# RWKV projections of a hybrid encoder layer as token chunks between the attention's steps, kept in DRAM until their head pair needs them

## The chip, the core and the metric

One core of a Trainium2 chip runs the whole program. TensorE (PE) multiplies, VectorE (DVE) and ScalarE (ACT) do elementwise work, GpSimd (POOL) does a little of it and issues some transfers, SyncE (SP) issues the weight transfers. Each engine works its own list of instructions in program order and waits on semaphores. The metric is the device time of one execution in microseconds.

## The reference, cut to what matters

Two layers are computed for 1024 prompt tokens and 32 sample tokens, which the kernel holds side by side as T = 1056 columns. In each layer one input projection feeds two groups of heads:

```python
P = h @ w_in                                   # h: normed tokens, 1024 wide
q, ka, va = rope(P[:, :512]), rope(P[:, 512:640]), P[:, 640:768]
pr = P[:, 768:]                                # r | k | v (512 each) | decay, iclr, gate lora (288)
attn = swa_banded(q, ka, va, sink)             # window of 128, chunks of 64; sample: with a cache
ps = pr + (previous_token(pr) - pr) * mu       # token shift
# rwkv: decay from tanh(xw) @ w2, a from xa @ a2, gate from sigmoid(xg) @ g2, delta rule along the
# tokens for each of 8 heads, group norm, bonus, gate
out = concatenate([attn, rw]) @ w_out
```

Cross-attention to 256 memory tokens and a SwiGLU network follow.

## The kernel before, in words

Tiles hold features on the 128 partitions and tokens along the row. A weight block of 128 output columns (1024 x 128, 512 KB) is loaded into one of two slots of WRAW, copied by ACT to WH in a rounded format (`split`), and DVE forms the rest WL = WRAW - WH (`lo`), after which the slot may be loaded again. The activations are split in the same way into HH and HL. A product is then three matmuls (WH·HH, WL·HH, WH·HL) for each of 8 pieces of the inner dimension. The tokens are cut in CH = 3 chunks of 352, each with its own PSUM bank, so one block is 3 chunks of 24 matmuls.

The part of a layer that the change touches runs in this order:

1. Ten input blocks: q (4), k (2), v (1), and the three lora blocks TWA, SG1, SG2. ACT copies each chunk from PSUM (`evac`). The lora blocks go to a buffer PRAW that is one token wider than T, and `shifted` on DVE forms the shifted rows, two subtractions and two multiply-adds, and `kept` saves the last columns. Then ACT applies tanh and sigmoid. PRAW lies over the space of the cosine and sine tables (R2, rows 6 and 7), so these are loaded behind the last lora block (`cos_free`).
2. Attention: a step of 128 queries (`tile`) for each of 8 token tiles, a last half step, and a part for the 32 sample tokens with the cache. PE's order in a step is `swapped` (rotary's half swap), for each group g of 4 heads `by_key` (transposes of the probabilities of the step before) and `scores`, then `weighted` for both groups, then `values`. DVE does `normalised(0)`, `rotary`, `normalised(1)`, `masked(0)`, `masked(1)`; ACT does the PSUM copies and `exps`. A barrier of ACT, DVE, PE and POOL ends this stage.
3. RWKV, four times (`Fori` over PAIRS, two heads each). A prologue projects r, k and v of the pair (`dense8`), shifts them (`row`), forms decay, key norm and bonus, and scales. Then `UNITS + 1` units of the delta rule, state output, and a group norm follow. "til_ready" is the semaphore that DVE gives when all inputs of the units stand ready.

No planner or table sets the order: it is the order in which the code of each engine is written. The names below are those of the code; in profile rows R stands for the tiles R1 and R2, WK for a new one.

Of the kernel before, what the change touches and what calls it, by code (L numbers as in the profile page):

```python
# [22 lines left out]
F32 = mybir.dt.float32  # L23
# [88 lines left out]
def build(nc, io, ctx):  # L112
    def sb(name, shape, dt=F32):
# [4 lines left out]
    HH, HL = sb("HH", [P, DB, T], F32R), sb("HL", [P, DB, T], F32R)  # L118
    GH, GL = sb("GH", [P, 2, T], F32R), sb("GL", [P, 2, T], F32R)
# [9 lines left out]
    AUX = sb("AUX", [P, 1088])  # L129
    PS = ctx.enter_context(nc.psum_tensor("PS", [P, 8 * 512], F32))  # L130

    x_spill = nc.dram_tensor("x_spill", [P, DB, T], F32, kind="Internal").ap()
    mix_dram = nc.dram_tensor("mix_dram", [P, DB, T], F32, kind="Internal").ap()
    mem_dram = nc.dram_tensor("mem_dram", [P, DB, MEM], F32, kind="Internal").ap()
# [44 lines left out]
    PRAW = r2flat[:, 6 * T:6 * T + T + 2]  # L179
# [65 lines left out]
    LW = AUX[:, 384:768]  # L245
# [14 lines left out]
    MEMT = r2flat[:, 2 * T:2 * T + DB * MEM].rearrange("p (b t) -> p b t", b=DB)  # L260

# [9 lines left out]
    def _(e):  # L271
# [26 lines left out]
        with e.Fori(0, DEPTH) as l:  # L298
# [14 lines left out]
            w8(1, io["w_in"], l, R0 + 3 * R_WIDTH)  # L313
            w8(0, io["w_in"], l, R0 + 3 * R_WIDTH + P)
            weight(1, w_block(io["w_in"], l, R0 + 3 * R_WIDTH + 2 * P, 32),
                   view=lambda d: d.rearrange("p (k n) -> p k n", k=DB)[:, :, 0:32])
            with e.Fori(0, PAIRS) as j:
                w8(0, io["w_in"], l, j * P + R0)

                e.wait_ge(S("w_free1"), 1)  # L320
                e.sem_inc(S("w_free1"), -1)
                lw = WRAW[:, 1, :]
                parts = ((lw[0:64, 0:P], io["rwkv_w2"][bass.ds(l, 1)]), (lw[64:128, 0:P], io["rwkv_a2"][bass.ds(l, 1)]),
                         (lw[:, P:2 * P], io["rwkv_g2"][bass.ds(l, 1), 0:P, :]),
                         (lw[0:32, 2 * P:3 * P], io["rwkv_g2"][bass.ds(l, 1), P:LORA_G, :]))
                for n, (dst, src) in enumerate(parts):
                    e.dma_start(dst, src.rearrange("a r n -> (a r) n")[:, bass.ds(j * P, P)]).then_inc(S("lw_part" if n < 3 else "w_full1"), 16)
                    if n == 2:
                        e.wait_ge(S("lw_part"), 48)
                        e.sem_inc(S("lw_part"), -48)  # L330
                for b in range(1, 3):
                    w8(b - 1, io["w_in"], l, j * P + R0 + b * R_WIDTH)
            stream(io["w_out"], l, 4)
# [27 lines left out]
    def _(e):  # L361
# [26 lines left out]
        with e.Fori(0, DEPTH) as l:  # L388
# [32 lines left out]
            e.wait_ge(S("cos_free"), 1)  # L421
            e.sem_inc(S("cos_free"), -1)
# [20 lines left out]

            rotary(P, 0)
# [118 lines left out]
    def _(e):  # L563
# [89 lines left out]
        with e.Fori(0, DEPTH) as l:  # L653
# [18 lines left out]
            for n in range(8):  # L672
                dense8(n % 2, 3 * (n % 2), "dense_psum")
            e.wait_ge(S("cos_pe"), 1)
# [24 lines left out]
            def values(n):  # L699
                e.wait_ge(S("vst_ready"), 1)  # L700
                e.sem_inc(S("vst_ready"), -1)
                transposes([(VST[:, 0:n], 0)], 7, "v_psum")
# [32 lines left out]
            def tile(i, last):  # L735

                if not last:
                    swapped(i, P)
                for g in range(2):
                    by_key(g, P, both)  # L740
                    if not last:
                        scores(g, P, both)
                for g in range(2):
                    weighted(g, P, both)
                if not last:
                    values(P)

            swapped(0, P)
            scores(0, P, both)
            scores(1, P, both)  # L750
            values(P)
            with e.Fori(0, TILES - 1) as i:
                tile(i * P + P, False)
            tile(None, True)
# [5 lines left out]
            cached = [(0, DEC_SEQ, 0), (1, P, DEC_SEQ)]  # L760
            swapped(SEQ, DEC_SEQ)
            values(DEC_SEQ)
            for g in range(2):
                scores(g, DEC_SEQ, cached)
                by_key(g, DEC_SEQ, cached)
                weighted(g, DEC_SEQ, cached)
# [164 lines left out]
            with e.Fori(0, PAIRS) as j:  # L931
                dense8(0, 0, "dense_psum")
                e.wait_ge(S("lw_ready"), 1)
                e.sem_inc(S("lw_ready"), -1)
# [10 lines left out]
                dense8(0, 0, "dense_psum")  # L945
                dense8(1, 3, "dense_psum", chunks=(0, 1))
# [5 lines left out]
                dense8(1, 3, "dense_psum", chunks=(2,), first=False)  # L952
# [175 lines left out]
    def _(e):  # L1128
# [90 lines left out]
        with e.Fori(0, DEPTH) as l:  # L1219
# [34 lines left out]
            def raw(m=P):  # L1254
                def dst(c):
                    if c < CH - 1:
                        return [(PRAW[0:m, 1 + c * CW:1 + (c + 1) * CW], 0, CW)]
                    w = SEQ - c * CW
                    return [(PRAW[0:m, 1 + c * CW:1 + SEQ], 0, w), (PRAW[0:m, SEQ + 2:T + 2], w, CW)]
                return dst  # L1260

            for n, (s, m) in enumerate(((1, P), (0, P), (1, 32))):
                e.wait_ge(S("praw_free"), 1)
                e.sem_inc(S("praw_free"), -1)
                evac(s, raw(m), m=m)
                give(e, "praw_ready")
            e.wait_ge(S("lora_ready"), 1)
            e.sem_inc(S("lora_ready"), -1)
            e.activation(TWA[0:64, :], TWA[0:64, :], ACT.Tanh).then_inc(S("act_done"), 1)
            e.wait_ge(S("act_done"), 1)  # L1270
            e.sem_inc(S("act_done"), -1)
            e.activation(SG1, SG1, ACT.Sigmoid).then_inc(S("act_done"), 1)
            e.wait_ge(S("act_done"), 1)
            e.sem_inc(S("act_done"), -1)
            e.activation(SG2[0:32, :], SG2[0:32, :], ACT.Sigmoid).then_inc(S("act_done"), 1)
            e.wait_ge(S("act_done"), 1)
            e.sem_inc(S("act_done"), -1)
# [14 lines left out]
            def values(n, slot):  # L1292
                e.wait_ge(S("v_psum"), 1)
                e.sem_inc(S("v_psum"), -1)
                copy(VT[0:n, slot, :], PS[0:n, 3584:3584 + P]).then_inc(S("act_done"), 1)
                e.wait_ge(S("act_done"), 1)
                e.sem_inc(S("act_done"), -1)
                give(e, "bank7")
# [37 lines left out]
            def tile(i, slot, last):  # L1336

                if not last:
                    value_stage(i, P)
                for g in range(2):  # L1340
                    by_key(g, P, (P, P))
                for g in range(2):
                    if not last:
# [1027 lines left out]
```

## Time and profile before

| | |
|---|---|
| median of 3 runs | 5038.05 us (5037.1 to 5039.85) |
| the profiled execution | 5030.11 us, its span 5028.5 us |
| PE busy | 3913.9 us, 78% of the span |
| DVE busy | 1932.6 us, 38% |
| ACT busy | 1427.0 us, 28% |
| POOL busy | 336.3 us, 7% |
| mean granted TensorE clock | 0.846 of full speed |

The profile's times count from the span's start. PE is busiest by far, but its share is a mean over stages with different limits. Layer 0 has its attention from 261.0 to 481.2 us and its first RWKV pair from there on; layer 1 has its attention from 2733.2 to 2953.3 us. In the timeline rows the first number is the start, the second the duration, and the bracket at the end tells how long the engine had been idle before and which queue line ended that.

### The profile page before, as it was taken

To read this page: it belongs to the slowest core of one execution; us is meant where nothing else is said; L and a number is where in the kernel's file an instruction comes from. 1 tells how busy PE (TensorE), PEld (TensorE's weight loads), DVE (VectorE), ACT (ScalarE), POOL (GpSimd) and SP (SyncE) were. 2 spreads that over 40 slices of the span, in tenths; PEclk is the share of its full clock that TensorE was granted. 3 is DMA by queue.
4 is the path that set the end of the run, shared out by engine and by line. 5 is a ranking of instruction groups with operands and counts; after the bars stand their busy time and mean duration, and the time that the engine had idled before them with its cause. 6 is when DMAs were issued, how large, how long until landed. Compare 5 with 4: busy or idle time off the path is not lost. (4 is left out here: it accounts for less than half of the span.)

```text
span 5028.5 us, 90738 instructions
## 1 busy us (share of the span) xinstructions
PE 3913.9 (78%) x32444; PEld 3592.6 (71%) x32444; DVE 1932.6 (38%) x3243; ACT 1427.0 (28%) x2837; POOL 336.3 (7%) x470
## 2 busy tenths in 40 slices
PE   4976677776676799999658767776767668999995
PEld 3955666666665699999657556665557567999994
DVE  3243443443243433333442533434432425333334
ACT  3233232331234311112242331332323343111113
POOL 0010111111000000000000101112110000000000
PEclk7967877887788899999878777877778888999997
DMA  4100000000210011111121000000002100111111
GB/s 165 32 19 15 11 20 3 20 24 2 99 34 17 26 47 46 46 42 50 33 94 34 13 20 3 20 17 6 23 11 103 34 17 26 42 50 46 46 46 47
DMA packets 211172, 182.19 MB, mean 36 GB/s; under 512 B 17524, under 2 KB 194884, under 8 KB 210080
## 3 DMA queue, kind: packets, MB, share of 16 engines
q1 hardware_dynamic: 199392, 128.60, 8.6%
q0 software_dynamic: 11456, 49.32, 2.5%
q8 instruction: 198, 3.24, 0.3%
q14 instruction: 126, 1.03, 0.1%
HBM read 152.23 MB, written 25.65 MB: 35 GB/s over the span
## 5 line engine op out<-in xcount | busy, mean ns | idle before, releaser
L583 PE MATMUL PS<-HH,WH 128*128 128x352 f32 (+1 forms) x3680 | 1205.3, 328 | 89.8 <-PEq L567 89.8
L583 PE MATMUL PS<-HH,WL 128*128 128x352 f32 (+1 forms) x3680 | 1190.0, 323 | 0.0
L583 PE MATMUL PS<-HL,WH 128*128 128x352 f32 (+1 forms) x3680 | 1188.4, 323 | 0.0
L583 PEld LDWEIGHTS PS<-HH,WH 128*128 128x128 f32 x3680 | 704.1, 191 | 109.2 <-issue 106.0
L583 PEld LDWEIGHTS PS<-HH,WL 128*128 128x128 f32 x3680 | 705.4, 192 | 0.8
L583 PEld LDWEIGHTS PS<-HL,WH 128*128 128x128 f32 x3680 | 702.9, 191 | 0.0
L1130 ACT COPY R<-PS 128x128 f32<-128x128 f32 (+9 forms) x843 | 291.1, 349 | 1316.3 <-ACTq L1143 577.4
L1708 DVE TENSOR_TENSOR WL<-WRAW,WH 128x1024 fp32r<-128x1024 f32 x226 | 293.2, 1297 | 867.3 <-DVEq L1707 867.3
L1130 ACT CAST WH<-WRAW 128x1024 fp32r<-128x1024 f32 x234 | 245.5, 1049 | 611.6 <-ACTq L1135 611.6
L574 PE MATMUL PS<-CST,R 128*128 128x128 f32 (+3 forms) x944 | 174.4, 347 | 273.1 <-PEq L567 273.0
L574 PEld LDWEIGHTS PS<-CST,R 128*128 128x128 f32 (+3 forms) x944 | 142.0, 180 | 306.5 <-issue 302.6
L1098 PE MATMUL PS<-GH,WH 128*128 128x352 f32 x1056 | 339.6, 322 | 0.0
L1098 PE MATMUL PS<-GH,WL 128*128 128x352 f32 x1056 | 339.6, 322 | 0.0
L1098 PE MATMUL PS<-GL,WH 128*128 128x352 f32 x1056 | 339.6, 322 | 0.0
L2327 DVE TENSOR_TENSOR R<-R,PS 128x352 f32<-128x352 f32 x480 | 222.1, 517 | 162.8 <-DVEq L2321 162.8
L2023 DVE TENSOR_TENSOR R<-R,PS 128x256 f32<-128x256 f32 (+1 forms) x344 | 129.2, 386 | 244.8 <-DVEq L2022 242.1
L831 PE MATMUL PS<-R 64*64 64x64 f32 (+1 forms) x2688 | 160.2, 260 | 70.8 <-PEq L567 38.5
L612 PE MATMUL PS<-HH,WH 128*128 128x352 f32 x384 | 131.7, 343 | 88.8 <-PEq L608 88.8
L1098 PEld LDWEIGHTS PS<-GH,WL 128*128 128x128 f32 x1056 | 198.4, 188 | 0.0
L1098 PEld LDWEIGHTS PS<-GL,WH 128*128 128x128 f32 x1056 | 198.3, 188 | 0.0
L1098 PEld LDWEIGHTS PS<-GH,WH 128*128 128x128 f32 x1056 | 198.3, 188 | 0.0
L831 PEld LDWEIGHTS PS<-R 64*64 64x64 f32 (+1 forms) x2688 | 134.0, 167 | 88.7 <-issue 84.5
(250 smaller groups left out, 5496.9 us busy)
## 6 DMA issues: line engine op xcount, KB each, us to landing
WRAW<-in_w_gate_up SPq DMA_DIRECT2D x88, 512.0 KB, 3.7
WRAW<-in_w_down SPq DMA_DIRECT2D x46, 512.0 KB, 3.2
WRAW<-in_w_in SPq DMA_DIRECT2D x38, 512.0 KB, 3.7
x_spill<-R POOLq DMA_DIRECT2D x2, 4224.0 KB, 12.8
R<-mix_dram POOLq DMA_DIRECT2D x16, 528.0 KB, 6.8
R<-x_spill POOLq DMA_DIRECT2D x2, 4224.0 KB, 20.0
WRAW<-in_w_mem_kv SPq DMA_DIRECT2D x16, 512.0 KB, 3.7
WRAW<-in_w_out SPq DMA_DIRECT2D x16, 512.0 KB, 3.7
```

The lines of the kernel that those rows point to most:

```text
L574: ins = e.matmul(PS[0:m, b * 512 + off:b * 512 + off + k], src, CST[0:k, C_ID:C_ID + k], is_transpose=True, start=True, stop=True)
L583: ins = e.matmul(out, lhs(k, wp), rhs(k, xp), start=first, stop=(k == n - 1 and xp == 1))
L612: ins = e.matmul(bank(3 * s + c, 0, CW), w[:, s, k * P:(k + 1) * P], h[:, k, chunk(c)], start=(k == 0 and w is WH and h is HH), stop=(k == ...
L831: ins = e.matmul(PS[q, at:at + w], heads(ELF, (s % 2) * 256, u)[q, g, :], heads(XXF, 0, u)[q, g, :], start=True, stop=True)
L1098: ins = e.matmul(bank(b, 0, CW), w[:, k, m * P:(m + 1) * P], g[:, k, chunk(c)], start=(k == 0 and w is WH and g is GH), stop=(k == 1 and g ...
L1130: return e.copy(dst, src)
L1708: e.tensor_tensor(WL[:, slot, :], WRAW[:, slot, :], WH[:, slot, :].bitcast(F32), ALU.subtract).then_inc(S("dve_done"), 1)
L2023: e.tensor_tensor(xx, xx, PS[0:n, k * 512:k * 512 + w], ALU.subtract).then_inc(S(("x_ready", "xt_ready")[k]), 1)
L2327: e.tensor_tensor(R2[:, m, chunk(c)], R2[:, m, chunk(c)], bank(b, 0, CW), ALU.add).then_inc(S(f"bank{b}"), 1)
```

## The change

The three lora blocks and the twelve blocks of r, k and v (BLOCKS = 15) leave their places. They become 45 chunks, `proj(k)` on PE, all in one PSUM bank (PROJ_BANK = 7), that stand between the steps of the attention: five in each step, six in the first, four behind the last. ACT copies each chunk into one of two buffers PR (`proj(k)` on ACT) and, after the third chunk of a block, splits the weights that the slot gets next. DVE's `after(k)` calls `shifted(n)` for every third chunk: `lo`, shift and kept columns. Blocks 3 to 14 go from SHIFTED to a DRAM scratch `rkv_dram` by SP, and each RWKV pair loads its three rows and its lora weights from DRAM as soon as the pair before has read the old ones (`rows_free`). The value transposes of the attention move from bank 7 to bank 0, the attention's loops are written out, the cosine and sine tables are loaded at the stage's start, and ACT's tanh and sigmoid for the lora rows stand behind the last step.

```diff
@@ sync (SP)
+            for n in range(BLOCKS + 2):
+                block_in(n)
+                if n >= 5:
+                    block_out(n - 2)
+            for k in range(2):
+                e.wait_ge(S(f"shifted_stored{k}"), 16)
             with e.Fori(0, PAIRS) as j:
-                w8(0, io["w_in"], l, j * P + R0)
...
+                e.wait_ge(S("rows_free"), 1)
+                e.sem_inc(S("rows_free"), -1)
...
+                for dst, src in parts:
+                    e.dma_start(dst, src.rearrange("a r n -> (a r) n")[:, bass.ds(j * P, P)]).then_inc(S("lw_full"), 16)
+                for b, dst, name in ((1, KF, "row_k"), (0, RR, "row_r"), (2, VV, "row_v")):
+                    e.dma_start(dst, rkv_dram[bass.ds(j + b * PAIRS, 1)].rearrange("a p t -> (a p) t")).then_inc(S(name), 16)
@@ tensor (PE)
-            for n in range(8):
+            for n in range(5):
                 dense8(n % 2, 3 * (n % 2), "dense_psum")
+            def proj(k):
+                n, c = divmod(k, CH)
+                slot, m = block_slot(n), block_rows(n)
+                if c == 0:
+                    e.wait_ge(S(f"w_ready{slot}"), 1)
+                    e.sem_inc(S(f"w_ready{slot}"), -1)
+                claim(PROJ_BANK)
...
+            def tile(t, k):
+                i = t * P
+                swapped(i, P)
+                proj(k)
+                by_key(0, P, both)
+                scores(0, P, both)
+                proj(k + 1)
+                by_key(1, P, both)
+                scores(1, P, both)
+                proj(k + 2)
+                weighted(0, P, both)
+                proj(k + 3)
+                weighted(1, P, both)
+                values(P)
+                proj(k + 4)
...
+            for t in range(1, TILES):
+                tile(t, 6 + 5 * (t - 1))
@@ scalar (ACT)
+            def tile(t, k):
+                value_stage(t * P, P)
+                proj(k)
+                by_key(0, P, (P, P))
+                exps(0, P, 256)
+                proj(k + 1)
+                by_key(1, P, (P, P))
+                exps(1, P, 256)
+                proj(k + 2)
+                weighted(0, P)
+                proj(k + 3)
+                weighted(1, P)
+                values(P, t % 2)
+                proj(k + 4)
@@ vector (DVE)
+            def after(k):
+                if k % CH == CH - 1:
+                    shifted(k // CH)
...
+            def tile(t, k):
+                mask = odd if t % 2 else even(t // 2)
                 normalised(0, P, 256)
+                rotary(t * P, P, t % 2)
+                after(k - 2)
+                after(k - 1)
                 normalised(1, P, 256)
+                after(k)
+                masked(0, P, 256, mask)
+                after(k + 1)
+                masked(1, P, 256, mask)
+                after(k + 2)
@@ vector (DVE), RWKV pair
-                row(0, RR)
-                lo(0)
...
-                lo(1)
-                row(1, KF)
-
+                e.wait_ge(S("row_k"), 16)
+                e.sem_inc(S("row_k"), -16)
...
-                lo(0)
-                row(2, VV)
```

How this moves instructions is seen at two places. The first is ACT in a step of the attention. Before, in the loop over steps, L1130 is `copy` (TMP<-PS are the copies of `by_key`, AUX<-PS those of `weighted` and `values`), L1285 and L1287 are `exps`:

```order
L1130 COPY TMP<-R 128x128
L1130 COPY TMP<-PS 128x2x128 x8
L1285 ACTIVATE R,ST<-R,ST 128x256 x4
L1287 ACTIVATE ST<-ST 128x4
L1130 COPY AUX<-PS 64x512
L1285 ACTIVATE R,ST<-R,ST 128x256 x4
L1287 ACTIVATE ST<-ST 128x4
L1130 COPY AUX<-PS 64x512
L1130 COPY AUX<-PS 128x128
```

In the changed kernel, step t = 3, from `value_stage` to `exps(1)`; WK<-PS are the copies of `proj`, CAST is `split`, L1361 and L1363 are `exps`:

```order
L1194 COPY TMP<-R 128x128
L1194 COPY WK<-PS 128x352
L1194 COPY TMP<-PS 128x2x128 x4
L1361 ACTIVATE R,ST<-R,ST 128x256 x4
L1363 ACTIVATE ST<-ST 128x4
L1194 COPY WK<-PS 128x320
L1194 COPY WK<-PS 128x32
L1194 CAST WH<-WRAW 128x1024
L1194 COPY TMP<-PS 128x2x128 x4
L1361 ACTIVATE R,ST<-R,ST 128x256 x4
L1363 ACTIVATE ST<-ST 128x4
```

The copy that frees bank 7 after the second chunk of the step now stands behind `exps(0)`, and the transposes' copies of group 1 stand behind it.

The second place is DVE between the two `masked` calls. Before, they followed each other (L1914 to L1926 is one call):

```order
L1914 SCALAR_TENSOR_TENSOR R<-PS,CST 128x1024
L1919 TENSOR_REDUCE ST<-R 128x4
L1922 SCALAR_TENSOR_TENSOR ST<-ST 128x4
L1926 TENSOR_TENSOR ST<-ST 128x4
L1914 SCALAR_TENSOR_TENSOR R<-PS,CST 128x1024
L1919 TENSOR_REDUCE ST<-R 128x4
```

In the changed kernel, step t = 3, from the end of `masked(0)` to the start of `masked(1)`; L1791 is `lo`, L1925 to L1949 are `shifted`:

```order
L2018 TENSOR_TENSOR ST<-ST 128x4
L1791 TENSOR_TENSOR WL<-WRAW,WH 128x1024
L1925 MEMSET WK 128x1
L1928 COPY WK<-PRM 128x1
L1936 TENSOR_TENSOR SHS<-WK 128x1024
L1939 TENSOR_TENSOR SHS<-WK 128x32
L1942 SCALAR_TENSOR_TENSOR SHS<-SHS,PRM,WK 128x1024
L1945 SCALAR_TENSOR_TENSOR SHS<-SHS,PRM,WK 128x32
L1949 COPY AUX<-WK 128x1 x2
L2006 SCALAR_TENSOR_TENSOR R<-PS,CST 128x1024
```

A whole shift stands between them. Since a block has 3 chunks and a step 5, its place differs from step to step. With t the step: in t = 1, 4, 7 a shift stands ahead of `normalised(1)` and one behind `masked(1)`; in t = 2, 5 one stands ahead of `masked(0)`; in t = 3, 6 one stands ahead of `normalised(1)` and one between the `masked` calls.

## Rows read from the trace of the kernel before

**Rows 1.** Windows: length, then busy us per engine, PE clock, DMA share, GB/s
```profile
261.00:481.20 220.20, 150.03 (x643) 114.03 (x643) 94.13 (x167) 76.81 (x274) 26.67 (x27) 0.66 0.03 12
481.20:544.20 63.00, 47.41 (x252) 41.39 (x252) 34.72 (x57) 24.44 (x36) 5.94 (x4) 0.91 0.10 29
686.60:742.00 55.40, 39.86 (x215) 33.80 (x214) 34.78 (x58) 23.99 (x35) 6.52 (x5) 0.92 0.14 43
2953.30:3021.00 67.70, 53.26 (x252) 44.82 (x252) 34.49 (x57) 24.44 (x36) 5.95 (x4) 0.83 0.10 27
```

**Rows 2.** Timeline, end of v's block, first `swapped`, last half step's first `by_key`
```profile
210.99 0.45 ACT L1130 COPY R<-PS 128x352 f32<-128x352 f32 x1 [3.36 <-ACTq L1143]
214.81 0.45 ACT L1130 COPY R<-PS 128x352 f32<-128x352 f32 x1 [3.37 <-ACTq L1143]
215.54 1.05 ACT L1130 CAST WH<-WRAW 128x1024 fp32r<-128x1024 f32 x1 [0.28 <-ACTq L1135]
261.04 1.19 PE L681 MATMUL PS<-R,CST 128*128 128x512 f32 x1 [12.02 <-PEq L567]
429.29 1.21 PE L574 MATMUL PS<-CST,R 128*128 128x128 f32 x8
```

**Rows 3.** Timeline, PE in one attention step
```profile
385.29 1.02 PE L681 MATMUL PS<-R,CST 128*128 x2
386.58 1.04 PE L574 MATMUL PS<-CST,R 128*128 128x128 f32 x8
...
396.17 3.78 PE L696 MATMUL PS<-R 64*128 64x256 f32 x8
...
403.98 1.93 PE L722 MATMUL PS<-TMP,AUX 128*64 128x128 f32 x16 [0.96 <-PEq L567]
```

**Rows 4.** Timeline, DVE's rotary, `normalised` and `masked`, ACT's `exps`
```profile
281.02 0.68 DVE L1886 TENSOR_TENSOR TMP<-PS,R 128x512 f32<-128x512 f32 x1
283.97 0.16 DVE L1936 TENSOR_TENSOR ST<-ST 128x4 f32<-128x4 f32 x1 [0.44 <-DVEq L1935]
284.60 1.22 DVE L1942 TENSOR_TENSOR R<-R,ST 128x1024 f32<-128x1024 f32 x1
394.71 1.23 DVE L1914 SCALAR_TENSOR_TENSOR R<-PS,CST 128x1024 f32<-128x1024 f32 x1 [1.63 <-DVEq L1905]
398.38 0.51 ACT L1285 ACTIVATE R<-R,ST 128x256 f32<-128x256 f32 x1 [1.31 <-ACTq L1282]
400.36 0.19 ACT L1287 ACTIVATE ST<-ST 128x4 f32<-128x4 f32 x1
```

**Rows 5.** Timeline, DVE's `lo` and `shifted` in an RWKV pair
```profile
707.83 1.23 DVE L1708 TENSOR_TENSOR WL<-WRAW,WH 128x1024 fp32r<-128x1024 f32 x1 [0.35 <-DVEq L1707]
715.04 1.23 DVE L1844 TENSOR_TENSOR R<-R 128x1024 f32<-128x1024 f32 x1 [5.26 <-DVEq L1843]
719.46 0.77 DVE L2114 TENSOR_SCALAR R<-R,PC 128x1056 f32<-128x1056 f32 x1 [0.24 <-DVEq L1862]
```

**Rows 6.** Timeline, an RWKV pair's prologue on ACT and DVE
```profile
699.59 0.55 ACT L1466 ACTIVATE R<-PS,PC 128x352 f32<-128x352 f32 x1 [0.28 <-ACTq L1465]
706.22 1.26 DVE L2107 TENSOR_TENSOR R<-R 128x1056 f32<-128x1056 f32 x1
711.97 0.20 ACT L1485 ACTIVATE EC<-EC 128x18 f32<-128x18 f32 x1
728.70 1.28 ACT L1496 ACT_TABLE_LOAD   x1 [0.34 <-ACTq L1495]
732.48 1.08 ACT L1499 ACTIVATE TMP<-TMP 128x1056 f32<-128x1056 f32 x1
741.84 0.11 DVE L2155 MEMSET AUX<- 128x64 f32 x1
```

**Rows 7.** Windows of PE: length, busy us, PE clock, DMA share, GB/s
```profile
481.20:484.30 3.10, 3.04 (x11) 0.51 0.22 53
733.70:745.00 11.30, 0.00 (x0) 0.50 0.07 19
```

More of the change, by code:

```diff
@@ L178, in build @@
     tflat = TMP[:, :, :].rearrange("p a t -> p (a t)")
-    PRAW = r2flat[:, 6 * T:6 * T + T + 2]
+    wkflat = WK[:, :, :].rearrange("p a t -> p (a t)")
+    PR = [wkflat[:, 16 * T + k * (T + 2):16 * T + (k + 1) * (T + 2)] for k in range(2)]
+    SHIFTED = (wkflat[:, 18 * T + 4:19 * T + 4], SHS[:, :])
     r1tail = R1[:, 7, :]
@@ L733, in _ @@
             both = [(0, 256, 0)]
[L735 to L746, printed above, removed]
+            def tile(t, k):
[13 more added lines that the diff above has]
+                proj(k + 4)
             swapped(0, P)
+            proj(0)
+            proj(1)
             scores(0, P, both)
+            proj(2)
             scores(1, P, both)
+            proj(3)
             values(P)
-            with e.Fori(0, TILES - 1) as i:
-                tile(i * P + P, False)
-            tile(None, True)
+            proj(4)
+            proj(5)
+            for t in range(1, TILES):
+                tile(t, 6 + 5 * (t - 1))
+            for g in range(2):
+                by_key(g, P, both)
+            proj(41)
+            for g in range(2):
+                weighted(g, P, both)
             keys_out(P, 1)
@@ L1334, in keys_out @@
                 give(e, "bank0", "ko_ready")
[L1336 to L1343, printed above, removed]
-                        exps(g, P, 256)
-                    weighted(g, P)
-                if not last:
-                    values(P, slot)
-            value_stage(0, P)
-            values(P, 0)
-            exps(0, P, 256)
-            exps(1, P, 256)
-            with e.Fori(0, TILES // 2 - 1) as i:
-                tile((i * 2 + 1) * P, 1, False)
-                tile((i * 2 + 2) * P, 0, False)
-            tile(SEQ - P, 1, False)
-            tile(None, None, True)
+            def tile(t, k):
[12 more added lines that the diff above has]
+                proj(k + 4)
+            value_stage(0, P)
+            proj(0)
+            proj(1)
+            exps(0, P, 256)
+            proj(2)
+            exps(1, P, 256)
+            proj(3)
+            values(P, 0)
+            proj(4)
+            proj(5)
+            for t in range(1, TILES):
+                tile(t, 6 + 5 * (t - 1))
+            for g in range(2):
+                by_key(g, P, (P, P))
+            proj(41)
+            for g in range(2):
+                weighted(g, P)
+            lora_gates()
             keys_out(P)
@@ L1376, in _ @@
             barrier(e, "act")
+            give(e, "rows_free")
             def by_token(u):
@@ L1777, in _ @@
         e.sem_inc(S("cst_dve"), -1)
-        give(e, "xin_free0", "xin_free1", "w_free0", "w_free1", "praw_free", "rt_free")
+        give(e, "xin_free0", "xin_free1", "w_free0", "w_free1", "praw_free0", "praw_free1", "rt_free")
+        for k in range(2):
+            e.sem_inc(S(f"shifted_stored{k}"), 16)
         e.memset(SHC, 0.0).then_inc(S("dve_done"), 1)
@@ L1968, in _ @@
             masked(0, P, 256, even(0))
+            after(2)
             masked(1, P, 256, even(0))
-            with e.Fori(0, TILES // 2 - 1) as i:
-                tile((i * 2 + 1) * P, 1, odd, False)
-                tile((i * 2 + 2) * P, 0, even(i + 1), False)
-            tile(SEQ - P, 1, odd, False)
-            tile(None, None, None, True)
+            for t in range(1, TILES):
+                tile(t, 6 + 5 * (t - 1))
+            normalised(0, P, 256)
+            normalised(1, P, 256)
+            after(41)
             e.wait_ge(S("kc_ready"), 1)
```

217 lines of the change are left out of this document (117 added, 100 removed).

## The prediction

> **What bounds the kernel now.** I read the page first: PE is busy for 78% of the span. A mean over stages does not say what a moved block costs, so I went to the windows by stage and then to the timeline of single stages. The windows show that both stages touched by the change wait on chains between engines [rows 1]: the attention takes 220.2 us with PE busy for 150.0 at a mean clock of 0.66, and the prologue of a pair takes 55.4 us (63.0 and 67.7 for the first pair of layer 0 and 1). In the timeline a dense chunk comes out of PSUM every 3.82 us at the full clock [rows 2], and I use D = 3.82. One attention step before has little work on PE: swap 1.3, transposes 1.04 twice, scores 1.9 twice (3.78 at half clock), weighted 1.93 twice, values 0.2, that is 11.2 at the full clock [rows 3]. Much of the attention is thus free room on PE. The question is whether five chunks (19.1 us) fit in it without holding up the chain.
>
> The other durations, per call. DVE: rotary 2.95, `normalised` 1.85, `masked` 3.67 from its start to ACT's `exps` [rows 4]. ACT: `exps` 2.2 [rows 4], a chunk's copy 0.45 (about 1.05 from PE's last matmul until bank 7 is free again, an estimate from the copy and the 0.28 us idle behind it), `split` 1.05 [rows 2]. A shift with its `lo`: 1.23 and 4.42 from the first subtraction to the next call [rows 5], with two one-column operations and the semaphores between them 6.6 in all.
>
> **What is gained.** *Start of the attention.* Before, the first swap starts at 261.04. v's last copy ends at 215.26, its split at 216.6, DVE's `lo` some 1.7 later [rows 2, 5]: the first swap can start at 218.4. Gain 42.6 a layer. The tables' load hides behind the dense blocks.
>
> *Prologues of pairs 1 to 3.* DVE's chain of the decay ends at 707.5 now, the sigmoids at 700.15 [rows 6]. Without r's chunks and shift, ACT has no copy and split of r ahead of its sigmoids: it can start when DVE has copied the pair's parameters, an estimated 691.1, needs 1.28 for the table [rows 6] and six times 0.83, and ends at 697.4, some 2.7 earlier. DVE has no `lo` and shift of r ahead of the decay either; I take 3.5 in all, so that the decay ends at 704.0. Call that moment 0. The exponentials end at 4.8 (711.97 + 0.20 against 707.5 [rows 6]), the key square 1.5 later, three matmuls for the key norm at half clock and the last maximum at 11.2, ln and exp with two table loads 4.9 later [rows 6], three DVE products (3.8) and the memset: til_ready at 20.3, where it was at 34.4 (741.95 less 707.5, [rows 6]). Gain 14.1 + 3.5 = 17.6 a pair. POOL's two products end at 10 and hide. The rows' transfers are issued when the pair before has its last outputs, some 20 us ahead of the prologue, and have 37 us until the first is read, so I cost them at nothing; each issue is SP's, which has nothing else to send there. If they were late, each us would be paid.
>
> *Pair 0.* Here the lora weights are fetched after the barrier: four issues and the landing, an estimated 5 us. Then sigmoids (to 12.7), decay (6.5), and 20.3 as above: 39.5 against 63.0 in layer 0 and 67.7 in layer 1 [rows 1]. Gain 23.5 and 28.2.
>
> Sum of gains: 2 x 42.6 + 6 x 17.6 + 23.5 + 28.2 = 242.5 us.
>
> **What is paid: the steps.** All engines work in order, so I walk one step, 0 being PE's swap, with chunks P0 to P4. PE: swap to 1.3, P0 to 5.1, transposes and scores of group 0 to 8.0, P1 to 11.85. DVE: rotary from 1.6 to 4.55.
>
> - *Steps 1, 4, 7.* A shift is in front of `normalised(1)`: DVE does it from 4.55 to 11.15, then normalises to 13.05. PE waits for group 1's probabilities until 13.3 and is through its scores at 16.2. `masked(0)` starts at 13.05, `exps(0)` 3.67 later and ends at 18.9. Only then does ACT's queue come to the copy of P1, and bank 7 is free at 19.7. PE stands from 16.2 to 19.7. P2 to 23.6; the same holds for P2's copy behind `exps(1)` (24.6), but weighted(0) covers it. P3, weighted(1), values, P4: the step ends at 35.3.
> - *Steps 2, 5.* The shift of P0's block stands ahead of `masked(0)`: DVE can begin `lo` at 7.25 and ends at 13.85. `exps(0)` to 19.7, bank 7 free at 20.5, PE stands from 14.8 to 20.5. End 36.0.
> - *Steps 3, 6.* As in step 1 until P1's copy, 19.75. But P1 closes a block whose shift stands ahead of `masked(1)`: split to 20.8, shift to 27.5, `exps(1)` from 31.2 to 33.4, P2's copy to 34.15. PE has done P2 and weighted(0) at 25.5 and waits 8.6 for bank 7. End 43.9.
> - *First step,* six chunks: P2 closes a block, the shift holds `masked(1)` to 26.65, `exps(1)` ends at 32.5, and P4 starts at 33.3. End 42.0.
>
> Sum: 42.0 + 3 x 35.3 + 2 x 36.0 + 2 x 43.9 = 307.7, where the start and seven steps took 168.2 (261.04 to 429.29, [rows 2]).
>
> *Behind the last step:* 51.9 before (to 481.2, [rows 1, 2]). Four chunks (15.3) now stand in a chain with nothing beside it, tanh and the sigmoids (three of 1.08 and a table load of 1.28, 4.5 [rows 6]) stand ahead of the keys' copy, and block 14's copy, split and shift (8.7) ahead of the sample's first `masked`: 28 us more, 80.
>
> *Clock.* PE's clock was at its low level, 0.50 (1.2 GHz), through an idle stretch of a prologue, and 0.51 through the first 3.1 us of matmuls of another [rows 7]; it did 11 matmuls there, and at D's pace it does 19.5. So I charge 2 us for each of the eight steps with a long stall: 16. The Trainium skill, "TensorE: Matmul & The Clock Gate", section on a second failure mode, says that micro-idles between matmul groups that cycle through PSUM banks can make the clock swing between its levels; if each of the 45 chunks restarted low, the estimate would be some 50 us more a layer than mine. v's chunks, which also go from bank to bank, came every 3.82 us [rows 2], and that is the full clock's pace.
>
> Attention after: 307.7 + 80 + 16 = 404, against 220.2: 183.6 more a layer, 367 in both.
>
> **The sum.** 367 - 242.5 = +124.7. The profiled execution took 5030.1 us, 8 below the median of 5038.05. 5030 + 125 = 5155, on the median's scale 5163; I give **5160**.
>
> **Rivals.** *The chunks fill PE's holes and nothing waits (faster).* This is what PE's idle time speaks for: a step would be PE's own 11.2 + 19.1 = 30.3, the first 34, the tail 80, no clock loss: 326, 106 more a layer; 5038 + 212 - 242.5 = 5008. Break-even is an attention of 341.5 us a layer, that is 32.5 us for a mean step if the first one takes 34. It needs the copy of P1 not to stand behind `exps(0)` for longer than PE can work on, and ACT's order speaks against that in every step. Chance 0.14.
>
> *The clock swings at each chunk (slower still).* 2 x 50 on top: 5260. Against it: PE stays busy for 15 us of each step without a hole. Chance 0.08.
>
> *Weights come late.* `block_in(n + 3)` is issued behind `block_out(n)`, which waits for the shift of block n. In steps 3 and 6 that shift ends at 11.15 and ACT wants the weights at 19.75. If the store and the load take over 8 us, DVE's second shift there is late by the rest: 5 us in four steps, 20 in all, 5180. It is inside my range, and I give it 0.10.
>
> *Change without effect:* the gains and the attention's growth cancel within 0.2% (10 us). It needs a mean step of just about 32.5. Chance 0.04.
>
> **How the numbers follow.** The forecast, attention of 380 to 425 us a layer, has 0.64 and its own range is 5110 to 5205. Lower, because my stalls could be 5 us too long in each step (80 us in all, 5080) if semaphores cost less than I charge and part of the shifts hides. Faster by over 0.2% (10 us, about what a measurement of this kernel can tell): 0.14; within: 0.04; slower: 0.82, the sum of the three slower cases. For 8 in 10 the range is 5060 to 5225; the faster case is left out below.
>
> **What would show it.** Right: the attention's window at about 400 us in each layer; PE idle behind the scores of group 1 in each step, ended by the claim of bank 7; ACT's copy of P1 directly behind `exps(0)`; steps 3 and 6 some 8 us longer than the others; prologues of 38 us; the first swap at about 218. Wrong: steps near 31 us with PE busy through, or prologues that wait for the rows of the DRAM scratch. The largest unknown is the clock.

## The result, and the profile after

The changed kernel takes 5144.62 us (median of 4 runs, 5137.79 to 5152.6), the kernel before 5037.58 beside it: ratio 1.0214, 95% interval 1.0196 to 1.0232. It is slower by 107 us. The prediction was 5160, from a sum of +124.7. The profiled execution took 5152.6 us, 122.5 more than that of before; it was the slowest of the four, so the medians' 107 is the better measure of the whole, and the profiles are used for single stages.

From the page of the changed kernel: PE's row, the most expensive chunk group (L618; behind the second bar its idle time), and the loads of the shifted rows (issues, KB, us to landing). The last line is the chunk group on the page of the kernel before.

```profile
PE 3899.4 (76%) x32444; PEld 3550.3 (69%) x32444; DVE 1916.3 (37%) x3219; ACT 1415.7 (27%) x2829; POOL 337.6 (7%) x470
L618 PE MATMUL PS<-HH,WH 128*128 128x352 f32 (+2 forms) x3680 | 1226.0, 333 | 174.4 <-PEq L602 174.3
R<-rkv_dram SPq DMA_DIRECT2D x24, 528.0 KB, 4.5
...
L583 PE MATMUL PS<-HH,WH 128*128 128x352 f32 (+1 forms) x3680 | 1205.3, 328 | 89.8 <-PEq L567 89.8
```

PE has as many instructions as it had, 32444; the idle time ahead of dense chunks grew from 89.8 to 174.4 us. Windows of the changed kernel in layer 0 (length, busy us of PE, PEld, DVE, ACT, POOL, then PE clock, DMA share, GB/s): steps 1 to 7 with the end of the first step, the stretch behind them, pair 0's prologue, and the whole attention.

```profile
261.40:548.00 286.60, 235.41 (x1332) 210.28 (x1333) 132.83 (x230) 87.53 (x270) 15.84 (x12) 0.90 0.13 42
548.00:631.00 83.00, 38.61 (x252) 34.08 (x251) 19.54 (x43) 21.00 (x58) 5.26 (x8) 0.71 0.13 42
631.00:669.60 38.60, 20.75 (x36) 9.71 (x36) 17.92 (x27) 16.20 (x20) 5.87 (x4) 0.54 0.14 47
219.96:630.90 410.94, 303.45 (x1723) 270.30 (x1723) 166.91 (x301) 115.81 (x353) 25.59 (x26) 0.85 0.13 41
```

Against [rows 1]: the attention took 220.2 us and takes 410.9; PE has 153 us more work in it and idles 107 us, where it idled 70. The prologue of pair 0 took 63.0 and takes 38.6.

The timeline of step 3 (start, us, engine, line; in the bracket the idle time before): PE's swap, its restarts with the chunks P2 and P3, and the next swap; then ACT's `exps` (L1361), chunk copies (L1194 WK<-PS) and `split` (CAST); then DVE's `lo` (L1791) and `masked` (L2006).

```profile
343.51 1.02 PE L731 MATMUL PS<-R,CST 128*128 128x512 f32 x2
363.09 0.63 PE L618 MATMUL PS<-HH,WH 128*128 128x352 f32 x1 [3.12 <-PEq L602]
377.72 0.63 PE L618 MATMUL PS<-HH,WH 128*128 128x352 f32 x1 [6.30 <-PEq L602]
389.52 1.02 PE L731 MATMUL PS<-R,CST 128*128 128x512 f32 x2
...
360.27 0.51 ACT L1361 ACTIVATE R<-R,ST 128x256 f32<-128x256 f32 x1 [9.05 <-ACTq L1358]
362.34 0.48 ACT L1194 COPY WK<-PS 128x320 f32<-128x320 f32 x2
363.18 1.04 ACT L1194 CAST WH<-WRAW 128x1024 fp32r<-128x1024 f32 x1 [0.35 <-ACTq L1199]
374.94 0.51 ACT L1361 ACTIVATE R<-R,ST 128x256 f32<-128x256 f32 x1 [9.25 <-ACTq L1358]
377.02 0.43 ACT L1194 COPY WK<-PS 128x352 f32<-128x352 f32 x1
...
348.05 1.23 DVE L1791 TENSOR_TENSOR WL<-WRAW,WH 128x1024 fp32r<-128x1024 f32 x1 [0.44 <-DVEq L1790]
356.60 1.22 DVE L2006 SCALAR_TENSOR_TENSOR R<-PS,CST 128x1024 f32<-128x1024 f32 x1
364.37 1.23 DVE L1791 TENSOR_TENSOR WL<-WRAW,WH 128x1024 fp32r<-128x1024 f32 x1 [4.37 <-DVEq L1790]
371.26 1.23 DVE L2006 SCALAR_TENSOR_TENSOR R<-PS,CST 128x1024 f32<-128x1024 f32 x1 [0.56 <-DVEq L1997]
```

Read it from PE backwards. PE starts P3 at 377.72, right behind ACT's copy at 377.02, because that copy gives bank 7 back. The copy stands behind `exps(1)` (374.94), this behind `masked(1)` (371.26), and this behind `lo` and the shift (364.37 to 370.7), although the scores had been there since 359.97. `lo` in its turn needs what `split` writes (363.18), and `split` stands in ACT's queue behind the copy of P1 and `exps(0)`. The PE row names only PE's own queue as releaser; the chain is found in the other engines' rows.

The starts of the swaps give the lengths of the first seven steps in layer 0, in us (the kernels below are those of the experiments):

| kernel | 0 | 1 | 2 | 3 | 4 | 5 | 6 | sum |
|---|---|---|---|---|---|---|---|---|
| changed | 46.4 | 37.7 | 39.5 | 46.0 | 37.9 | 39.1 | 46.1 | 292.7 |
| e1_copy_first | 45.9 | 33.0 | 34.8 | 38.2 | 33.2 | 34.5 | 38.3 | 257.8 |
| e2_shift_last | 45.9 | 37.7 | 34.0 | 40.3 | 37.9 | 34.0 | 40.5 | 270.3 |
| e3_both | 46.5 | 33.0 | 30.7 | 37.4 | 33.6 | 30.7 | 37.9 | 249.8 |
| e4_best | 34.4 | 31.2 | 30.7 | 42.1 | 34.9 | 30.7 | 44.1 | 248.0 |
| e6_best_order | 34.8 | 31.2 | 30.7 | 35.7 | 31.4 | 30.7 | 37.1 | 231.6 |
| e7_best_tail | 34.3 | 31.3 | 30.7 | 37.3 | 31.6 | 30.7 | 37.3 | 233.1 |

Behind the last step of the changed kernel: PE's two long waits, ACT's tanh and the table load for the sigmoids, and the last block's shift on DVE.

```profile
569.59 0.45 PE L609 MATMUL PS<-CST,TMP 128*128 128x128 f32 x1 [6.29 <-PEq L602]
603.15 0.80 PE L609 MATMUL PS<-CST,R 32*32 32x32 f32 x8 [16.86 <-PEq L602]
...
564.09 1.08 ACT L1345 ACTIVATE R<-R 64x1056 f32<-64x1056 f32 x1 [0.35 <-ACTq L1344]
565.28 1.28 ACT L1348 ACT_TABLE_LOAD   x1
...
590.78 1.22 DVE L1936 TENSOR_TENSOR WK<-WK 128x1024 f32<-128x1024 f32 x1 [0.37 <-DVEq L1935]
```

The gains are there too. In pair 1, DVE's last operation on the decay and the memset that stands for `til_ready`, to be held against [rows 6]:

```profile
827.08 1.26 DVE L2191 TENSOR_TENSOR R<-R 128x1056 f32<-128x1056 f32 x1
...
848.46 0.11 DVE L2240 MEMSET AUX<- 128x64 f32 x1
```

From the decay's end to `til_ready` it is 20.1 us, where it was 34.4.

### The profile page after: what moved, and what is told of

It reads as the page before. It is cut to its first block and busy times, and to the rows that moved or that the text cites. A ratio compares the mean times of both kernels' runs of the same rounds, so it can differ in the third digit from the quotient of the medians.

```text
span 5151.0 us, 90659 instructions
## 1 busy us (share of the span) xinstructions
PE 3899.4 (76%) x32444; PEld 3550.3 (69%) x32444; DVE 1916.3 (37%) x3219; ACT 1415.7 (27%) x2829; POOL 337.6 (7%) x470
## 5 line engine op out<-in xcount | busy, mean ns | idle before, releaser
L618 PE MATMUL PS<-HH,WH 128*128 128x352 f32 (+2 forms) x3680 | 1226.0, 333 | 174.4 <-PEq L602 174.3
L618 PE MATMUL PS<-HH,WL 128*128 128x352 f32 (+2 forms) x3680 | 1205.0, 327 | 0.0
L618 PE MATMUL PS<-HL,WH 128*128 128x352 f32 (+2 forms) x3680 | 1202.8, 327 | 0.0
L618 PEld LDWEIGHTS PS<-HH,WH 128*128 128x128 f32 (+1 forms) x3680 | 712.7, 194 | 202.3 <-issue 196.3
L618 PEld LDWEIGHTS PS<-HH,WL 128*128 128x128 f32 (+1 forms) x3680 | 713.1, 194 | 3.4
L618 PEld LDWEIGHTS PS<-HL,WH 128*128 128x128 f32 (+1 forms) x3680 | 710.7, 193 | 3.1
L1791 DVE TENSOR_TENSOR WL<-WRAW,WH 128x1024 fp32r<-128x1024 f32 x226 | 278.3, 1231 | 960.0 <-DVEq L1790 960.0
L1194 ACT COPY R<-PS 128x128 f32<-128x128 f32 (+7 forms) x723 | 249.1, 345 | 1109.2 <-ACTq L1496 400.2
L1194 ACT CAST WH<-WRAW 128x1024 fp32r<-128x1024 f32 x226 | 237.1, 1050 | 614.9 <-ACTq L1199 614.9
L609 PE MATMUL PS<-CST,R 128*128 128x128 f32 (+3 forms) x944 | 155.9, 321 | 269.9 <-PEq L602 269.8
L899 PE MATMUL PS<-R 64*64 64x64 f32 (+1 forms) x2688 | 147.0, 247 | 59.1 <-PEq L602 41.9
```

Source lines behind the costliest of these rows:

```text
L609: ins = e.matmul(PS[0:m, b * 512 + off:b * 512 + off + k], src, CST[0:k, C_ID:C_ID + k], is_transpose=True, start=True, stop=True)
L618: ins = e.matmul(out, lhs(k, wp), rhs(k, xp), start=first, stop=(k == n - 1 and xp == 1))
L899: ins = e.matmul(PS[q, at:at + w], heads(ELF, (s % 2) * 256, u)[q, g, :], heads(XXF, 0, u)[q, g, :], start=True, stop=True)
L1194: return e.copy(dst, src)
L1791: e.tensor_tensor(WL[:, slot, :], WRAW[:, slot, :], WH[:, slot, :].bitcast(F32), ALU.subtract).then_inc(S("dve_done"), 1)
```

## The experiments

"Before" in the results is the kernel before, run on the same chip.

**e1_copy_first**: ACT's chunk copies ahead of the `exps`.

```diff
                 by_key(0, P, (P, P))
-                exps(0, P, 256)
                 proj(k + 1)
+                exps(0, P, 256)
                 by_key(1, P, (P, P))
-                exps(1, P, 256)
                 proj(k + 2)
+                exps(1, P, 256)
```

> Edit: in each of the steps 1 to 7, ACT copies chunk P1 ahead of exps(0) and chunk P2 ahead of exps(1); DVE's order stays. Theory (bank 7 waits for a copy that is queued behind the softmax): PE's waits of 3 to 6 us ahead of P2 and P3 go, steps 1, 4, 7 fall from 37.8 to about 32, steps 2 and 5 from 39.3 to 32.5, steps 3 and 6 from 46 to 36 (there the shift ahead of masked(1) still holds exps(1) and with it the copy of weighted(0)). About 50 us a layer, 5045 in all. Rival (PE's own work and the clock fill the steps): no more than 10 us in all, 5135.

Measured: 5068.72 us, ratio to before 1.0054 (1.0032 to 1.0075); 76 us less than the changed kernel. Every step from 1 on is shorter (table). The queueing of the copy is a cause, but the steps stop short of PE's own 30.7: in steps 3 and 6 the wait of 6.3 us before P3 is gone, and PE waits 4.4 and 4.7 us ahead of `weighted(1)` instead, whose bank comes free behind `exps(1)`, and this is late by the shift.

**e2_shift_last**: DVE's shifts out of the way of the maxima.

```diff
                 normalised(1, P, 256)
-                after(k)
                 masked(0, P, 256, mask)
-                after(k + 1)
                 masked(1, P, 256, mask)
+                after(k)
+                after(k + 1)
                 after(k + 2)
```

> Edit: in steps 1 to 7 DVE does the shifts due behind chunk P0 and P1 after masked(1) instead of ahead of it; ACT's order stays. Theory: steps 1, 4, 7 stay at 37.8, steps 2 and 5 fall to about 32, steps 3 and 6 from 46 to 37. About 33 us a layer, 5079 in all. Rival (PE's own work and the clock fill the steps): 5135.

Measured: 5099.61 us, 1.0123 (1.0101 to 1.0144); 45 us less. Steps 1 and 4 are untouched, 2 and 5 are 5.5 and 5.1 us shorter, 3 and 6 are 5.7 and 5.6: just the steps in which a shift stood ahead of a maximum.

**e3_both**: the two edits together.

> Edit: those of the two kernels before together. Theory: the steps come to 31 to 32 us, close to PE's own 30.3, 64 us a layer, 5016 in all, that is below the kernel before (5038): the chunks fit once nothing in order stands in front of their copies. Rival: what one edit frees the other held anyway, so no more than e1 alone, 5045.

Measured: 5057.29 us, 1.0036 (1.0024 to 1.0048); 87 us less, where the two alone give 76 and 45: they work on the same chain in part. The window over step 2 of layer 0 in e3:

```profile
299.72:330.41 30.69, 30.69 (x191) 28.00 (x190) 16.91 (x28) 10.91 (x36) 0.39 (x1) 1.00 0.08 25
```

PE is busy for all of it, at the full clock. The 30.3 us that the prediction gave as PE's own work of a step with five chunks is 30.69, and it is reached. Still e3 is 41 us above its expectation: of the 64 us expected in a layer, 43 came (292.7 to 249.8). The first step was not edited. Steps 3 and 6 have another wait, here ACT's `split` and PE's P0 in step 3:

```profile
331.91 1.04 ACT L1194 CAST WH<-WRAW 128x1024 fp32r<-128x1024 f32 x1 [6.67 <-ACTq L1199]
...
335.25 0.63 PE L618 MATMUL PS<-HH,WH 128*128 128x352 f32 x1 [3.39 <-PEq L602]
```

`split` waits 6.67 us for weights that SP issued at 327.75, the copy that frees bank 7 stands behind it, and PE stands 3.39 us. The next kernel shows this wait again.

**e4_best**: e3 with ACT's new order in the first step too, and DVE's shifts at most one between the `masked` calls.

```diff
-                after(k - 2)
-                after(k - 1)
                 normalised(1, P, 256)
                 masked(0, P, 256, mask)
+                after(k - 1)
                 masked(1, P, 256, mask)
                 after(k)
                 after(k + 1)
                 after(k + 2)
+                after(k + 3)
...
             masked(0, P, 256, even(0))
-            after(2)
             masked(1, P, 256, even(0))
+            after(2)
```

> Edit: ACT's order of e1, also in the first step; DVE in steps 1 to 7 normalised(0), rotary, normalised(1), masked(0), the shift behind the last chunk of the step before, masked(1), then the shifts of P0 to P3; in the first step the shift behind masked(1). Theory: seven steps of 30.6 and a first of 33, 83 us a layer less than now, 4980 in all. Rival (a DVE with two shifts at a step's end is late for the next step's rotary): steps of 33 or more, 5020.

Measured: 5044.61 us, 1.0013 (1.0002 to 1.0024), 100 us less than the changed kernel, 65 more than expected. The first step is cured (46.4 to 34.4), but steps 3 and 6 are longer than in e3. In e4, ACT's `split` waits 6.76 us at the end of step 2, and SP's queue shows for what:

```profile
316.91 1.04 ACT L1194 CAST WH<-WRAW 128x1024 fp32r<-128x1024 f32 x1 [6.76 <-ACTq L1199]
...
312.05 0.37 SPq L348 DMA_DIRECT2D rkv_dram<-SHS  x1
312.66 0.38 SPq L298 DMA_DIRECT2D WRAW<-in_w_in  x1
```

The load of the weights (312.66) is issued directly behind the store of a shifted block (312.05), which waits for DVE's shift. `split` starts 4.3 us later, when it has landed. This is the prediction's rival "Weights come late", and e3 has it already. The next two runs test it from both sides.

**e5_order_only**: the changed kernel with the stores two places later in SP's queue.

```diff
             for n in range(BLOCKS + 2):
                 block_in(n)
-                if n >= 5:
-                    block_out(n - 2)
+                if n >= 7:
+                    block_out(n - 4)
+            for n in range(BLOCKS - 2, BLOCKS):
+                block_out(n)
```

> The changed kernel with one edit on SP's queue: the store of a shifted block is issued two blocks later in the queue (block_out(n - 4) behind block_in(n), where block_out(n - 2) stood), so no weight load waits behind a store that waits for a shift. In e4_best ACT stood 6.76 us for the weights of a block in the third step. In the changed kernel itself ACT's split at 363.18 us follows its last copy by 0.35 us, so the weights are there in time, because the copy is late. Theory (the copies behind the exps and the shifts ahead of the maxima set the steps, the weights only once these are gone): no change, 5145 us, at most 6 less. Rival (late weights are a part of the 37 us that the long steps lose in the changed kernel): 10 us a layer less, 5125.

Measured: 5152.34 us, 1.0216 (1.0199 to 1.0233), against 1.0214 for the changed kernel. The wait for weights costs nothing there, since another one is longer.

**e6_best_order**: e4 with the same edit on SP.

> e4_best with the same edit on SP's queue. e4's steps in layer 0 were 34.4, 31.2, 30.7, 42.1, 34.9, 30.7, 44.1, about 32; the two long ones have ACT waiting 6.76 us for the weights of a block, then PE 3.5 us for bank 7 and two waits of 1.6 behind it, part of it at the low clock. Theory (the load stands behind the store in SP's queue): the two long steps come to 31 to 34 us and the ones behind them to 31, some 22 us a layer, total 5000 us. Rival (PE's clock and the DVE's late shift make these steps long, the weights only fill the same time): at most 5 us a layer, 5035.

Measured: 5012.09 us, 0.9936 (0.992 to 0.9953), 33 us below e4 (39 by the ratios, each to its own runs of before): the same edit that did nothing in e5. `split` in e6 has no wait left but the one behind its copy:

```profile
312.19 1.04 ACT L1196 CAST WH<-WRAW 128x1024 fp32r<-128x1024 f32 x1 [0.35 <-ACTq L1201]
```

It is 12 us above the expectation, since steps 3 and 6 remain at 35.7 and 37.1. Windows of e6 over the start of step 3 and over the first 3 us of its chunk P1, and PE's two waits between them:

```profile
317.01:323.30 6.29, 5.29 (x30) 4.47 (x28) 4.82 (x9) 1.20 (x3) 0.48 (x1) 1.00 0.43 138
328.50:331.50 3.00, 3.00 (x11) 2.93 (x11) 2.26 (x2) 0.00 (x0) 0.00 (x0) 0.50 0.00 0
...
323.96 1.06 PE L611 MATMUL PS<-CST,R 128*128 128x128 f32 x8 [1.66 <-PEq L604]
326.60 2.04 PE L748 MATMUL PS<-R 64*128 64x256 f32 x8 [1.58 <-PEq L604]
```

PE waited 1.66 and 1.58 us for DVE, which comes late out of two shifts at the end of step 2, and the next chunk began at a clock of 0.50 instead of 1.00. That these make up the whole difference to 30.7 was not tested.

**e7_best_tail**: e6 with the stretch behind the last step rearranged.

```diff
@@ PE
-            proj(42)
             swapped(SEQ, DEC_SEQ)
+            proj(42)
             values(DEC_SEQ)
-            proj(43)
             for g in range(2):
                 scores(g, DEC_SEQ, cached)
-                if g == 0:
-                    proj(44)
+                proj(43 + g)
@@ ACT, in tile(t, k) behind by_key(0); lora_gates() behind the last step goes
+                if t == 4:
+                    lora_gates()
@@ DVE
-                if g == 0:
-                    after(44)
                 masked(g, DEC_SEQ, DEC_SEQ + P, None)
                 normalised(g, DEC_SEQ, DEC_SEQ + P)
+            after(44)
```

On ACT the copies behind the last step follow PE's new order: `value_stage` stands ahead of `proj(42)`, `proj(43)` behind `exps(0)`, `proj(44)` behind the second `by_key`.

> e6 with the stretch behind the last step rearranged: tanh and the two sigmoids run on ACT in the fourth step, behind the key copies of its first half; chunks 43 and 44 stand on PE in the two waits of the sample's groups, behind their scores; the last block's shift stands on DVE behind the sample's last normalisation. In e4 PE stood 6.3 us for the gates and 16.9 us for the chunk's copy, split and shift with the sample's maximum behind them. Theory (these stand alone in a chain): 4.5 and a table load of 1.3, a copy, split and shift of 8.7, and most of two chunks of 3.8 come off, about 17 us a layer: 34 us below e6, near 4965. Rival (the shift and the store of the last block end the stretch themselves, since the pairs wait for them): 10 us a layer at most, 20 below e6.

Measured: 4963.01 us, 0.9843 (0.9826 to 0.9859): 49 us below e6, and 79 us below the kernel before, 5041.6 beside it. The pairs' first matmul starts at 542.8 instead of 567.7, 24.9 us a layer earlier. The pieces that I had listed add up to 22.1, of which I had taken 17 for fear of overlap; the gain is larger than all of them. They were not tried apart. In e7, PE's wait ahead of the sample's first transposes of probabilities, and the window over the whole attention:

```profile
511.24 0.80 PE L611 MATMUL PS<-CST,R 32*32 32x32 f32 x8 [2.79 <-PEq L604]
...
219.63:538.90 319.27, 288.18 (x1723) 255.97 (x1723) 173.78 (x302) 116.11 (x353) 25.74 (x26) 0.94 0.16 52
```

The wait of 16.86 us has become 2.79 (e6 still has 16.86 there), and the attention takes 319.3 us instead of 410.9.

**e8_chunks_ahead**: all 45 chunks in one run ahead of the first swap, the attention's steps without chunks (on PE, ACT and DVE).

```diff
+            for k in range(3 * BLOCKS):
+                proj(k)
+            proj = lambda k: None
             swapped(0, P)
-            proj(0)
-            proj(1)
             scores(0, P, both)
...
```

> The changed kernel with all 45 chunks in one run ahead of the first swap, and steps without chunks: no chunk lies beside an attention chain. Each chunk then costs its 3.82 us and the turn of bank 7 (PE's end to the copy's give, about 1.05): 4.87 x 45 = 219 us. The steps are as before, 220 us, with the gates (4.5) and the last block's copy and split: about 450 us a layer from the first of it to the barrier, where the changed kernel takes 411. Theory (the interleaving hides 39 us a layer in spite of its stalls): 5145 + 78 = 5223 us. Rival (the steps' stalls eat all that is hidden): 5145, within 15 us.

Measured: 5314.26 us, 1.0536 (1.0518 to 1.0555), 91 above the theory. The run of chunks did what was expected (223.0 us for 45, where 219 were expected), the steps did not. Windows of e8 over both:

```profile
219.10:442.10 223.00, 185.04 (x1080) 169.98 (x1081) 66.44 (x130) 35.49 (x72) 0.00 (x0) 0.99 0.20 60
442.11:657.34 215.23, 141.65 (x505) 107.76 (x505) 90.36 (x153) 65.15 (x233) 20.22 (x19) 0.62 0.03 11
```

With the same work the steps take 215.2 us, before it was 168.3. One step of e8 on ACT, where L1191 TMP<-PS are the copies of `by_key`, AUX<-PS that of `weighted(0)`, and L1358 is `exps`; then PE's `weighted(1)` and DVE's `masked(1)`:

```profile
522.24 0.65 ACT L1191 COPY TMP<-PS 128x256 f32<-128x256 f32 x2 [0.90 <-ACTq L1376]
531.47 0.51 ACT L1358 ACTIVATE R<-R,ST 128x256 f32<-128x256 f32 x1 [7.66 <-ACTq L1355]
533.55 0.61 ACT L1191 COPY TMP<-PS 128x256 f32<-128x256 f32 x2
...
539.45 0.51 ACT L1358 ACTIVATE R<-R,ST 128x256 f32<-128x256 f32 x1 [4.36 <-ACTq L1355]
...
541.52 0.56 ACT L1191 COPY AUX<-PS 64x512 f32<-64x512 f32 x1
...
542.35 3.64 PE L772 MATMUL PS<-TMP,AUX 128*64 128x128 f32 x16 [5.46 <-PEq L602]
...
535.78 1.22 DVE L2000 SCALAR_TENSOR_TENSOR R<-PS,CST 128x1024 f32<-128x1024 f32 x1 [4.58 <-DVEq L1991]
```

The copies of group 1's transposes (533.55) stand directly behind `exps(0)`, and the copy of `weighted(0)` (541.52) behind `exps(1)`. PE's `weighted(1)` follows that copy, after 5.46 us of idle time; it is not `weighted(0)`, as I had put it in the next expectation. Beside moving chunks, the change had also put `by_key(1)` behind `exps(0)` and `weighted(0)` behind `exps(1)`. Both swaps cost: `masked(1)` takes a semaphore that ACT gives behind the copies of `by_key(1)`, so it starts at 535.78, right behind the last of them (534.44 and 0.65), although group 1's scores were done at 533.28; this holds `exps(1)` back by some 2.2 us. And `weighted(1)` waits for `exps(1)` by way of the copy of `weighted(0)`, whose matmuls had ended at 536.89.

**e9_ahead_old_order**: e8 with ACT's order of before within a step.

```diff
                 by_key(0, P, (P, P))
-                exps(0, P, 256)
                 by_key(1, P, (P, P))
-                exps(1, P, 256)
+                exps(0, P, 256)
                 weighted(0, P)
+                exps(1, P, 256)
                 weighted(1, P)
```

> e8_chunks_ahead with ACT's order within a step as before the change: both groups' key copies first, then exps(0), weighted(0), exps(1), weighted(1), where the changed order has the key copies of group 1 behind exps(0) and weighted(0) behind exps(1). In e8 a step takes 26.5 us against 20.7 before, PE stands 5.46 us ahead of weighted(0), and ACT's second pair of copies starts right behind exps(0) although its transposes were done 4 us earlier; start and seven steps take 212.3 us against 168.3. Theory (ACT's new order costs an attention without chunks 44 us a layer): 5314 - 88 = 5226 us. Rival (the extra time is PE's low clock, 0.62, after a run at 0.99, not the order): within 15 us of e8, 5314.

Measured: 5238.38 us, 1.0386 (1.0359 to 1.0413), 76 below e8 of the 88 expected. The window of e9 over the same steps, and the copies of `by_key(1)` in one of them, now taken as soon as the transposes are done:

```profile
442.38:618.05 175.67, 130.09 (x506) 97.31 (x505) 90.35 (x153) 66.79 (x233) 20.14 (x19) 0.68 0.04 14
...
517.89 0.65 ACT L1191 COPY TMP<-PS 128x256 f32<-128x256 f32 x2 [6.45 <-ACTq L1376]
```

39.6 us a layer come back, 79 in both, so ACT's order explains most of what e8 is above its expectation. The rival was PE's low clock: it is still at 0.68 here, and the time came back all the same. The two swaps were not tried apart; by the rows of e8 both have a share. So the projections in one run, with nothing beside them, cost 5238; interleaved as in the changed kernel 5145; interleaved as in e7 4963.

## Why the prediction was right

Its forecast was 5160 (range 5060 to 5225), slower, by stalls between engines in the attention's steps that outweigh shorter prologues. The terms for layer 0; the pairs are measured from the end of the attention to POOL's load behind them, 481.2 to 1298.6 before and 630.9 to 1359.8 after; the steps end where the last half step's first `by_key` starts, at 551.2:

| term, us a layer | predicted | measured |
|---|---|---|
| first swap earlier | 42.6 | 41.1 |
| pair 0, prologue | 23.5 | 24.4 |
| pairs 0 to 3 in all | 76.3 | 88.5 |
| start and seven steps, clock included | 323.7 | 331.3 |
| behind the last step | 80 | 79.7 |
| attention | 404 | 410.9 |
| change of the layer | +64.7 | +61.2 |

In layer 1 the terms are smaller. There v's `split` starts 65.1 us later than before (2687.36, now 2752.51), and POOL's load behind the pairs 117.7 us later (3778.3, now 3896.0), so this layer grew by 52.6, where the sum has 60.0. Both layers together have +114, and the remaining 9 us of the profiled 122.5 lie in stages that the change leaves alone.

- *The steps.* Predicted with 2 us of clock each: 44.0, 37.3, 38.0, 45.9, 37.3, 38.0, 45.9. Measured: 46.4, 37.7, 39.5, 46.0, 37.9, 39.1, 46.1, and 38.6 for the last, predicted as 37.3. The pattern and its causes stood: e1 takes 76 us away by the copy's place, e2 45 by the shift's, and only in the steps named. The rival "the chunks fill PE's holes and nothing waits" fails in the changed kernel, and its 30.3 us step is what e3 and later versions reach where those waits are gone. It was a true floor, barred by the order of ACT and DVE.
- *The clock.* P2 in step 3, after 3.12 us idle, took 6.36 us (363.09 to 369.45) instead of 3.82, and P3, after 6.30 us idle, took 5.91 (377.72 to 383.63): a stall can cost 2.1 to 2.5 us on top of itself. I had charged one for a step. Steps 3 and 6 have two and still met the forecast, because the first is not paid: PE waits for bank 7 anyway, and P3 starts 34.2 us into step 3, where the walk has 34.15; only its wait is 6.3 us and not 8.6. The rival that the clock swings at each chunk (5260) is out: in the same step P0 ran at 1.00 (window at the end), and in e3's step 2 it was 1.00 throughout.
- *The tail.* 79.7 against 80, with the two waits where they were named. e7 shows that 25 us of it were only order.
- *Late weights.* Given 0.10 and 20 us. In the changed kernel it costs nothing (e5). In step 3 the load is issued at 355.3; with the 4.3 us that one took in e4 it lands some 3.6 us (an estimate) before ACT comes to it at 363.18, because ACT itself is held by `exps(0)`. Cure the first wait and this one is next, 33 us (e4 to e6).
- *The pairs.* Here the sum was 12.2 us a layer too low, out of two errors. The four prologues gave some 71 us and not 76.3: in pair 1 it is 20.1 from the end of the decay on, against 20.3 predicted, but the decay ended 19.3 us behind the pair before instead of 20.8, 1.5 earlier and not 3.5. And the units and outputs behind the prologues, where I had counted nothing, were 17 us shorter in all (1.8 to 8.1 a pair). Windows of pair 1 from `til_ready` to DVE's last output, before and after:

```profile
741.84:884.16 142.32, 103.31 (x1845) 89.04 (x1846) 47.12 (x124) 32.77 (x95) 23.96 (x38) 0.73 0.01 3
848.46:986.43 137.97, 95.22 (x1819) 79.34 (x1819) 46.77 (x124) 32.32 (x94) 23.98 (x38) 0.80 0.05 16
```

PE's clock is higher there, 0.80 against 0.73, and it is busy 8 us less, of which about 4 are the next pair's first chunk of r, gone from this window. That the clock makes the 4.4 us is not shown by any run. The rows' transfers, put at nothing, cost nothing in the prologue: DVE's first operation on the key row starts at 828.70, 0.36 us behind the decay.
- *Not seen.* The prediction walked ACT's new order for the chunk copies and missed what the new order of its other copies does by itself: 40 us a layer in an attention without chunks. In the changed kernel it did not spoil the sum, because the chunks fill that wait: e7 keeps `by_key(1)` behind `exps(0)` and `weighted(0)` behind `exps(1)` and has steps of 30.7.

The attention was 7 us longer and the pairs gained 12 us more; these errors cancel in part, and that the sum is nearer than its terms is luck. So is a part of the nearness of 122.5 to 124.7: the medians differ by 107, 15 us less than the forecast's 122.

## What to carry to other kernels

Work that is moved into an engine's holes brings its copies, splits and stores into the queues of the other engines, and what decides is where these stand in queues that run in order: here the same 45 chunks gave +2.1% or -1.6% with nothing but a new order. Walk one period with the moved item's claim and release in each queue, and compare with the first engine's own work; the difference is what reordering can win. When one wait is removed, look which comes next (copy, shift, weights, tail): an edit that does nothing alone, as in e5, can be worth 33 us behind another.

## What the runs showed of the hardware

Two things that I had not expected. PE's clock stayed at 0.99 through e8's 223 us of chunks, although PE stood still for about 1 us after every chunk of 3.8; but two waits of 1.66 and 1.58 us shortly one after the other in e6 were followed by a chunk that began at the low level, 0.50 (1.2 GHz), and so was one of 3.12 us in the changed kernel, here in windows over P0 and over the start of P2 in step 3:

```profile
344.61:348.63 4.02, 4.02 (x26) 3.98 (x25) 2.63 (x5) 0.13 (x1) 0.00 (x0) 1.00 0.00 0
363.09:366.40 3.31, 3.31 (x11) 3.31 (x12) 1.44 (x3) 2.24 (x5) 0.00 (x0) 0.50 0.00 0
```

The Trainium skill, "TensorE: Matmul & The Clock Gate", section on a second failure mode, says that short idles between groups that cycle through PSUM banks make the clock swing. e8's chunks have such idles, though all in one bank, and their clock did not swing; what several banks in turn would do, e8 does not show. The other: an attention of short matmuls alone runs PE at a mean of 0.62 to 0.68 (e8, e9, [rows 1]), and with the chunks between them at 0.97 through the steps of e7. The attention's own matmuls then take half of what they took at the low clock (`scores` of group 0 in step 3 of the changed kernel 1.99 us, against 3.78 in [rows 3]), a gain of filling the holes that the prediction had not priced apart.

```profile
219.63:490.00 270.37, 257.62 (x1519) 229.31 (x1520) 157.28 (x265) 104.08 (x309) 22.05 (x20) 0.97 0.17 56
...
349.60 1.99 PE L746 MATMUL PS<-R 64*128 64x256 f32 x8
```
